# Second attention of a two-block kernel: negated scores with a running minimum, softmax sums of the moba heads applied with the gate, the differential map built over its first sum, separate value buffers

### What is the reference?

```python
def moba(q, k, v, slopes):      # 8 heads of 64, q and k normalised per head
    s = q @ k.T * 64 ** -0.5 - slope * dist      # causal
    return softmax(s) @ v
def diff(q, k, v, lam, slopes): # 4 heads, two components of 64, v of 128
    p1, p2 = (softmax(q_i @ k_i.T * 64 ** -0.5 - slope * dist) for i in (1, 2))
    return (p1 - lam * p2) @ v
m_out = moba(mq, mk, mv) * silu(mg)
d_out = rms_norm(diff(dq, dk, dv), subln) * (1 - lambda_init) * silu(dg)
x = x + concat([m_out, d_out]) @ w_out
# slopes: 2^-1 ... 2^-8 for the moba heads, 2^-2, 2^-4, 2^-6, 2^-8 for the differential ones
```

### What does the change do?

- The gains of the queries and the slopes change sign, so scores and bias are negated; the row maximum becomes a row minimum, and the exponential takes scale -1 with that minimum as its bias. The step that negated the maxima goes. Each block of a map can be exponentiated as soon as its own minimum is there.
- The two heads of a moba chunk swap places, so that one bias map serves a differential head and the moba head after it.
- The maps of moba heads are transposed without division. The reciprocal sums are spread over 128 columns by DVE (`den_spread`), transposed by PE (`den_rows`), and multiplied into the gate (`gate_row`).
- The differential map is p1 - (lam d1 / d2) p2 with both unnormalised (`joined`), which is d1 times the map; since a norm follows, only its epsilon is scaled by d1 squared, which PE adds into the sum of squares by four matmuls (`square_sum`).
- Differential values get buffers of their own (`vd_hi`, `vd_lo`), so the zero gaps of the moba values are written once by POOL rather than four times by DVE.
- The last steps of the differential norm (`root`) and the order of DVE's program change.

```diff
...
 d_sq = place("d_sq", [P, T], F32, at["y_qk"] + 4 * T * 4)
-d_v = place("d_v", [P, T], F32, at["y_qk"] + 4 * T * 12)
 d_y = place("d_y", [P, T], F32, at["y_qk"])
+vd_hi = place("vd_hi", [P, TB, P], F32R, at["y_qk"] + 4 * T * 12)
+vd_lo = place("vd_lo", [P, TB, 2 * CONV], F32R, at["v2_tok"])
+d_v = place("d_v", [P, T], F32, at["y_qk"] + 4 * T * 13)
+rx_d = place("rx_d", [P, TB, P], F32, at["y_qk"] + 4 * T * 8)
+rx_m = place("rx_m", [P, TB, P], F32, at["y_qk"] + 4 * T * 5)
 gate_g = place("gate_g", [P, KC, T], F32, at["b_lo"])
...
-def value_parts(c, buf, src):
-    if is_diff(c):
-        return buf[:, :, 0:P], src
-    return (buf[:, :, :].rearrange("p b (h f) -> p b h f", f=64)[:, :, 0:3:2, :],
-            src.rearrange("p b (h f) -> p b h f", f=64))
+def half_of(c, head):
+    return head if is_diff(c) else 1 - head
+def kind_of(c):
+    return 0 if is_diff(c) else 1
+def chunk_values(c, buf):
+    j = chunk_of(c)
+    return buf[:, :, j * P:(j + 1) * P]
+def by_heads(buf):
+    return buf.rearrange("p b (h f) -> p b h f", f=64)
...
     def scores2(c, head):
-        rows = slice(64 * head, 64 * head + 64)
+        at_row = 64 * half_of(c, head)
+        rows = slice(at_row, at_row + 64)
         hd = 2 * c + head
...
     def transposes(c, head=0):
         tq = tq_of(c, head)
-        pe.wait_ge(p2_norm, tq + 1)
+        if is_diff(c):
+            pe.wait_ge(p2_joined, c // 2 + 1)
+            if c:
+                pe.wait_ge(row2_used, c // 2)
+        else:
+            pe.wait_ge(p2_exp, 2 * c + head + 1)
         if tq:
...
     def values2(c, head=0):
         tq = tq_of(c, head)
-        cols = slice(64 * head, 64 * head + P)
+        at_col = 64 * half_of(c, head)
+        if is_diff(c):
+            v_hi2, v_lo2 = vd_hi, chunk_values(c, vd_lo)
+        else:
+            v_hi2, v_lo2 = v2_hi[:, :, at_col:at_col + P], v2_lo[:, :, at_col:at_col + P]
         if head == 0:
...
             if not is_diff(c):
-                pe.wait_ge(gap_zeroed, c // 2 + 1)
-            if c:
-                pe.wait_ge(out_read, c)
+                pe.wait_ge(gap_zeroed, 2)
+                pe.wait_ge(dvar_ready, c // 2 + 1)
+            elif c:
+                pe.wait_ge(out_read, c // 2)
         pe.wait_ge(ptl_ready, tq + 1)
...
             w = slice(P_COL[j], P_COL[j] + width)
-            mm = products(ps[:, OUT_BANK, j * P:T], v2_hi[:, j, cols], v2_lo[:, j, cols],
+            mm = products(ps[:, OUT_BANK, j * P:T], v_hi2[:, j, :], v_lo2[:, j, :],
                           pt_hi[:, w], pt_lo[:, w], first=j == 0 and head == 0)
         mm.then_inc(av2_ready, 1)
+    def den_rows(c):
+        pe.wait_ge(rx_ready, c + 1)
+        pe.wait_ge(ptl_ready, tq_of(c, 1) + 1)
+        for b in range(TB):
+            mm = pe.transpose(ps[:, PT_BANK, b * P:(b + 1) * P], rx_m[:, b, :], ident[:, :])
+        mm.then_inc(row2_ready, 1)
     def gate_half(c, half):
...
     def square_sum(c):
         pe.wait_ge(dsq_ready, c // 2 + 1)
-        pe.matmul(ps[:, OUT_BANK, :], ones[:, :], d_sq[:, :], start=True, stop=True).then_inc(dss_ready, 1)
+        pe.wait_ge(rx_ready, c + 1)
+        pe.matmul(ps[:, OUT_BANK, :], ones[:, :], d_sq[:, :], start=True, stop=False, skip_group_check=True)
+        for b in range(TB):
+            mm = pe.matmul(ps[:, OUT_BANK, b * P:(b + 1) * P], rx_d[:, b, :], ident[:, :], start=False,
+                           stop=b == TB - 1, skip_group_check=True)
+        mm.then_inc(dss_ready, 1)
     def out_chunks(t, first, last):
...
             out_chunks(1, 0, KC - 2)
+        den_rows(c + 1)
         values2(c + 1, 1)
...
     out_chunks(1, KC - 2, KC)
-    pe.wait_ge(out_read, KC)
+    pe.wait_ge(out_read, KC // 2)
     for t in range(2, KC):
...
     def stage_v2(c):
         act.wait_ge(tile_drained, CREDIT + T_V2 + (4 if is_diff(c) else 8))
-        if c:
-            act.wait_ge(av2_ready, tq_of(c))
-        j = chunk_of(c)
-        dst, src = value_parts(c, v2_hi, v2_tok[:, :, j * P:(j + 1) * P])
-        act.activation(dst, src, ACT.Copy).then_inc(v2_hi_ready, 1)
+        if c == 0:
+            act.wait_ge(qk2_lo, 2)
+        if c > 1:
+            act.wait_ge(av2_ready, tq_of(c - 2, 1) + 1 if not is_diff(c) else tq_of(c - 2) + 1)
+        src = chunk_values(c, v2_tok)
+        if is_diff(c):
+            act.activation(vd_hi[:, :, :], src, ACT.Copy).then_inc(v2_hi_ready, 1)
+        else:
+            act.activation(by_heads(v2_hi[:, :, :])[:, :, 0:3:2, :], by_heads(src), ACT.Copy).then_inc(v2_hi_ready, 1)
     def exponentials(c, head):
-        act.wait_ge(max_ready, 2 * c + head + 1)
-        for b in (3, 2, 0, 1):
+        for n, b in enumerate((3, 2, 0, 1)):
+            act.wait_ge(s2_biased, 4 * (2 * c + head) + n + 1)
             w = slice(S_COL[b], S_COL[b] + (b + 1) * P)
-            e = act.activation(s2[:, head, w], s2[:, head, w], ACT.Exp,
-                               bias=neg_max[:, head, b:b + 1], accum_out=den[:, head, b:b + 1])
+            e = act.activation(s2[:, head, w], s2[:, head, w], ACT.Exp, scale=-1.0,
+                               bias=smax[:, head, b:b + 1], accum_out=den[:, kind_of(c), half_of(c, head), b:b + 1])
         e.then_inc(p2_exp, 1)
     def high_probs(c, head=0):
...
         split_unit(U_V2 + n)
-    stage_v2(0)
     stage_qk2(0)
...
     split_unit(U_V2 + 7)
+    stage_v2(0)
     split_unit(U_G2)
...
         up_pairs(i, range(4))
-    ts(small[:, 5:6], col("moba_q"), 0.125, ALU.mult)
-    ts(small[:, 6:7], col("diff_q"), 0.125, ALU.mult)
+    ts(small[:, 5:6], col("moba_q"), -0.125, ALU.mult)
+    ts(small[:, 6:7], col("diff_q"), -0.125, ALU.mult)
     ts(small[:, 7:8], col("subln"), 1.0 - LAMBDA_INIT, ALU.mult)
...
     def slopes(c, head=0):
-        n = 16 + c // 2 if is_diff(c) else 8 + 2 * (c // 2) + head
+        n = 9 + c if is_diff(c) else 7 + c
         if 2 * c + head:
...
             dve.tensor_tensor_reduce(out=s2[:, head, w], in0=psf[:, S_BANK * 512 + w.start:S_BANK * 512 + w.stop],
-                                     in1=bias_h[:, (3 - b) * P:T], scale=1.0, scalar=-3.0e38,
-                                     op0=ALU.add, op1=ALU.max,
+                                     in1=bias_h[:, (3 - b) * P:T], scale=1.0, scalar=3.0e38,
+                                     op0=ALU.add, op1=ALU.min,
                                      accum_out=smax[:, head, b:b + 1]).then_inc(s2_biased, 1)
-        dve.wait_ge(s2_biased, 4 * (hd + 1))
-        ts(neg_max[:, head, :], smax[:, head, :], -1.0, ALU.mult).then_inc(max_ready, 1)
-    def normalised(c, head):
-        dve.wait_ge(p2_exp, 2 * c + head + 1)
-        V.do(dve.reciprocal(rden[:, head, :], den[:, head, :]))
+    def joined(c):
+        dve.wait_ge(p2_exp, 2 * c + 2)
+        V.do(dve.reciprocal(rden[:, :], den[:, 0, 1, :]))
         V.wait()
-        if is_diff(c) and head:
-            V.do(ts(rden[:, 1, :], rden[:, 1, :], small[:, 4:5], ALU.mult))
-            V.wait()
+        V.do(dve.scalar_tensor_tensor(out=fac[:, :], in0=rden[:, :], scalar=small[:, 4:5], in1=den[:, 0, 0, :],
+                                      op0=ALU.mult, op1=ALU.mult))
+        V.wait()
         for b in (3, 2, 0, 1):
             w = slice(S_COL[b], S_COL[b] + (b + 1) * P)
-            r = rden[:, head, b:b + 1]
-            if not is_diff(c):
-                x = ts(s2[:, head, w], s2[:, head, w], r, ALU.mult)
-            elif head == 0:
-                V.do(ts(s2[:, 0, w], s2[:, 0, w], r, ALU.mult))
-            else:
-                x = dve.scalar_tensor_tensor(out=s2[:, 0, w], in0=s2[:, 1, w], scalar=r, in1=s2[:, 0, w],
-                                             op0=ALU.mult, op1=ALU.add)
-        if not is_diff(c) or head:
-            x.then_inc(p2_norm, 1)
+            x = dve.scalar_tensor_tensor(out=s2[:, 0, w], in0=s2[:, 1, w], scalar=fac[:, b:b + 1], in1=s2[:, 0, w],
+                                         op0=ALU.mult, op1=ALU.add)
+        x.then_inc(p2_joined, 1)
+    def den_small(c):
+        dve.wait_ge(p2_exp, 2 * c + 2)
+        if is_diff(c):
+            V.do(dve.scalar_tensor_tensor(out=den[:, 0, 0, :], in0=den[:, 0, 0, :], scalar=P * EPS, in1=den[:, 0, 0, :],
+                                          op0=ALU.mult, op1=ALU.mult))
+        else:
+            V.do(dve.reciprocal(den[:, 1, :, :], den[:, 1, :, :]))
+    def den_spread(c):
+        V.wait()
+        dve.wait_ge(qk2_lo, 4 if is_diff(c) else 6)
+        if is_diff(c):
+            r = den[:, 0, 0, :].rearrange("p (b o) -> p b o", o=1).to_broadcast([P, TB, P])
+            dve.tensor_copy(rx_d[:, :, :], r).then_inc(rx_ready, 1)
+        else:
+            r = den[:, 1, :, :].rearrange("p h (b o) -> p b h o", o=1).to_broadcast([P, TB, 2, 64])
+            dve.tensor_copy(by_heads(rx_m[:, :, :]), r).then_inc(rx_ready, 1)
     def low_probs(c, head=0):
...
     def gated(c):
-        dve.wait_ge(gate_act, c + 1)
+        dve.wait_ge(row2_used, c // 2 + 1)
         dve.wait_ge(av2_ready, tq_of(c, 1) + 1)
...
```

(77 more changed lines are left out.)

### What does the profiler show before the change?

One profiled execution on the slowest core, in us unless ns is written; L12 is line 12 of the kernel. 1 busy time (PEld: TensorE's weight loads), 2 busy tenths in 40 slices (PEclk: granted clock), 3 DMA queues, 4 the chain that ended last, 5 costly groups with the idle time before them and its releaser, 6 DMA issues.

```text
span 1125.4 us, 13320 instructions
## 1 busy us (share of the span) xinstructions
PE 1070.3 (95%) x4850; PEld 873.2 (78%) x4850; DVE 543.8 (48%) x863; ACT 448.3 (40%) x646; POOL 510.3 (45%) x302
## 2 busy tenths in 40 slices
PE   6899999999999899999999999989999889898978
PEld 5688787888888778888888888878885777777757
DVE  5599763653362655343343300036212358989531
ACT  5222336788552433322233322233322235667421
POOL 3344454934334424444444464452442435648343
PEclk9899999999999999999999999999999999989989
DMA  6222221122142212222223233331231211101021
GB/s 213 75 94 94 75 94 56 38 66 67 56 169 93 94 54 92 97 93 93 93 97 108 94 99 106 112 121 48 76 100 50 75 57 38 38 19 38 19 84 48
DMA packets 25964, 91.02 MB, mean 81 GB/s; under 512 B 3008, under 2 KB 3136, under 8 KB 25792
## 3 DMA queue, kind: packets, MB, share of 16 engines
q1 hardware_dynamic: 25920, 90.42, 24.0%
HBM read 88.31 MB, written 2.10 MB: 80 GB/s over the span
## 4 chain that ended last, share of the span: by engine, by line
PE 85%; DVE 7%; issue 4%; POOL 2%; ACT 1%; DMA 0%; SPq 0%; DVEq 0%; ACTq 0%; POOLq 0%
PE ps L384 27%; PE ps L385 26%; PE ps L386 26%; PE ps L669 1%; PE ps L722 1%; PE ps L513 1%; DVE s L1252 1%; POOL w_lo L1768 1%; DVE s L1667 1%; PE ps L507 1%; PE ps L421 1%; DVE s L1644 1%; DVE att L1715 1%; DVE pt_lo L1260 0%; DVE v_tok L1252 0%
## 5 line engine op out<-in xcount | busy, mean ns | idle before, releaser
L1768 POOL TENSOR_TENSOR w_lo<-w_raw,w_hi 128x1024 fp32r<-128x1024 f32 x155 | 369.9, 2388 | 521.1 <-ACT w_hi L833 478.5
L833 ACT ACTIVATE w_hi<-w_raw 128x1024 fp32r<-128x1024 f32 (+1 forms) x151 | 157.9, 1046 | 359.4 <-PE ps L386 358.8
L384 PE MATMUL ps<-a_hi,w_hi 128*128 128x512 f32 x496 | 202.0, 407 | 22.3 <-POOL w_lo L1768 8.5
L385 PE MATMUL ps<-a_lo,w_hi 128*128 128x512 f32 x496 | 197.6, 398 | 0.0
L386 PE MATMUL ps<-a_hi,w_lo 128*128 128x512 f32 x496 | 197.5, 398 | 0.0
L384 PE MATMUL ps<-b_hi,w_hi 128*128 128x512 f32 x432 | 170.6, 395 | 12.0 <-issue 8.6
L385 PE MATMUL ps<-b_lo,w_hi 128*128 128x512 f32 x432 | 169.4, 392 | 0.0
L386 PE MATMUL ps<-b_hi,w_lo 128*128 128x512 f32 x432 | 169.3, 392 | 0.0
L384 PEld LDWEIGHTS ps<-a_hi,w_hi 128*128 128x128 f32 x496 | 96.1, 194 | 45.4 <-issue 16.7
L386 PEld LDWEIGHTS ps<-a_hi,w_lo 128*128 128x128 f32 x496 | 95.8, 193 | 21.1
L385 PEld LDWEIGHTS ps<-a_lo,w_hi 128*128 128x128 f32 x496 | 96.1, 194 | 19.4 <-issue 0.2
(11 more groups left out here) (288 smaller groups left out, 1695.3 us busy)
## 6 DMA issues: line engine op xcount, KB each, us to landing
w_raw<-weights SPq DMA_DIRECT2D x159, 512.0 KB, 3.2
resid<-x_t SPq DMA_DIRECT2D x8, 256.0 KB, 5.3
resid<-x_t SPq DMA_DIRECT2D x1, 2048.0 KB, 9.5
out_t<-out_sb SPq DMA_DIRECT2D x8, 256.0 KB, 2.0
w_raw<-weights SPq DMA_DIRECT2D x2, 256.0 KB, 4.5
vec<-vecs SPq DMA_DIRECT2D x1, 220.0 KB, 8.7
vec<-vecs SPq DMA_DIRECT2D x1, 4.0 KB, 1.8
```

The lines of the kernel that those rows point to most:

```text
L384: pe.matmul(out, s_hi, m_hi, start=first, stop=False, skip_group_check=True)
L385: pe.matmul(out, s_hi, m_lo, start=False, stop=False, skip_group_check=True)
L833: act.activation(w_hi[:, k % 2, 0:width], w_raw[:, k, 0:width], ACT.Copy).then_inc(hi_ready, 1)
L1768: pool.tensor_tensor(w_lo[:, k % 2, 0:width], w_raw[:, k, 0:width], w_hi[:, k % 2, 0:width].bitcast(F32), ALU.subtract).then_inc(lo_ready, 1)
```

### How long did it take before?

| | |
|---|---|
| median of 3 runs | 1129.59 us |
| profiled execution | 1127.81 us |
| its span in the profile | 1125.4 us |
| busy share of the span | PE 95%, DVE 48%, ACT 40%, POOL 45% |
| chain of work that ended last | PE 85%, DVE 7%, issue 4%, POOL 2%, ACT 1% |
| second attention in the trace | from about 909 us (first bias map) to 1081 us (last gated output) |

### Faster or slower?

Run time went up by 0.82%.

The changed kernel took 1138.61 us (median of 12 runs) beside 1128.74 us of the kernel before (12 runs next to them): ratio 1.0082, 95% interval 1.0065 to 1.0099, so about 9.3 us or 0.8% slower. Its profiled execution took 1136.19 us, with a span of 1134.2 us.

What follows compares the result with a forecast made beforehand. PE was taken to set the end of the attention stretch, with DVE almost a second bottleneck. Idle time -8, clock -5 and PE work +5.2 us gave about -8 us, so 1121.5 us, range 1112 to 1131.

Steps and rivals of the forecast that it cites:

- half of PE's idle time was to go when DVE had less to do: Attention stretch: with DVE relieved, half of PE's 15.4 us idle time goes, -8 us.
- the clock that would come with it: Attention stretch: half of the roughly 10 us lost to PE's granted clock of 0.93 goes too, -5 us.
- near 30: Attention stretch: DVE loses near 30 of its 121 us, as divisions and negated maxima go and about 10 us return.
- the 4.95 us in one chunk: Differential map: its wait for the combination stays; that took 4.95 us in one chunk while POOL was busy.
- The term for PE's added work: Attention, on PE's path: four transposes 0.44 us, added sums of squares about 0.86 us; four times 1.3 gives +5.2 us.
- The strongest rival named in the forecast: Attention: PE's waits hang on exponential, combination, split; 2 us go, 5.2 us work comes, 1133 us; slower by over 0.2%: 0.13.

### Why was the prediction wrong?

The forecast was 1121.5 us, 0.7% faster, with 1112 to 1131 us as the range; the kernel took 1138.61 us, 0.8% slower. (The terms of its sum give -7.8 us, which is 1121.8.)

**The step that failed: half of PE's idle time was to go when DVE had less to do.** The forecast put 8 us on that, from 15.4 us of idle time in the attention's stretch, and 5 us on the clock that would come with it. DVE's load did fall about as forecast, from 121.55 to 95.65 us against "near 30" less. But PE's idle time went only from 15.4 to 14.9 us, and the granted clock from 0.93 to 0.95. From the value copy on DVE with which the attention's loop begins to the end of the kernel PE stood idle 27.3 us in both kernels. The gain stayed away for the second cause below, and the main cause, for which the forecast put nothing down, made the kernel slower. The spans of the two traces differ by 8.8 us: 6.9 us of that lie in the stage of the main cause, before the loop, and 1.6 us behind it.

**The main cause of the slowdown, that the forecast did not have at all: one moved copy.** The change places ACT's copy of chunk 0's values behind the split of a weight unit, V2+7, and that split waits until PE has ended unit V2+5. POOL's program asks for that copy before it makes the low part of the unit before, V2+6, so POOL stood 13.5 us, and PE 5.05 us, for weights whose high part had long been ready. Behind the gap PE's first nine matmuls followed each other at about 0.43 us instead of 0.23, with a mean granted clock of 0.54, nearly all at the lower level of 1.2 GHz. In the traces this stage lost 6.9 us. With POOL's step put behind the weights the changed kernel fell from a ratio of 1.0082 to 1.0018, 7.2 us. The same copy moved in the kernel before, and nothing else, made it slower by 0.86% (0.57 to 1.15%), as much as the whole change. The diff shows the move in two lines.

**The second cause, for which the gain stayed away: DVE's combination of the two differential maps came up against POOL.** The 4.0 us for which PE had waited for split maps went. But the combination now ran while POOL was multiplying and splitting. It took 4.95 us in three chunks (2, 4 and 6) rather than in one, and 4.00 us in chunk 0 (elsewhere before 1.94 us), and PE's waits for it rose from 4.5 to 10.0 us. With POOL held in those three chunks until the combination was done, it took 1.94 us again and the changed kernel became 8.2 us faster (ratio 1.0009, 0.9990 to 1.0028). Of that the trace shows 4.8 us as PE's waits for the combination; that edit also put POOL's gate ahead of its product, and with that order alone, which left POOL idle for part of the combination (2.97 us), the kernel became 6.8 us faster. The forecast had seen the 4.95 us in one chunk and said that POOL was busy then, but took it as given instead of asking in which chunks it would come next. In the kernel before, DVE came to the combination of chunks 2 and 4 3.6 us after the exponentials, when POOL had just finished: on the way an earlier step of DVE had met POOL and taken 2.95 us instead of 0.75; in the changed kernel it came 0.5 us after them, while POOL was still at work.

On this point the Trainium skill has a rule in "SBUF — State Buffer", section "Who interferes with whom": a DVE instruction that reads two inputs from SBUF contends with a GpSimd instruction that reads SBUF, and the one that starts second blocks until the first has finished. The traces agree. With POOL idle throughout, the combination took 1.94 us, with one POOL instruction of 1.29 us in its last part 2.97 us, and with POOL busy almost throughout 4.95 us; in the middle case the 256-column block that met POOL took 1.50 us, longer than the 384-column one with 0.61 us.

**The term for PE's added work was sized right, but not all of it was shown to lie on the path.** Forecast: 0.86 us for the added sums of squares and 0.44 us for the transposes, for each of four chunk pairs. In the chain of the changed kernel they took 0.89 and 0.44 us. But without most of that work (4.9 us by these figures) the kernel became only about 1 us faster, with overlapping intervals, and PE's wait for the combination grew by 1.1 us. So part of it filled a wait, and how much it costs in a kernel without that wait was not measured.

**The strongest rival named in the forecast, 1133 us, had half of the mechanism.** It said that PE's waits hang on exponential, combination and split rather than on DVE's load. The combination did become the wait that ends last. The split did not: its 4.0 us vanished. And the rival too left out the moved copy.

**What is left with both collisions taken out.** With POOL's value step behind the weights and POOL held until the combination, the changed kernel took 1120.79 us, ratio 0.9931 (0.9901 to 0.9962). That this is near the forecast's 1121.5 us is no proof of its sum: it is another kernel, and from the value copy to the end PE's idle time is 22.5 us there against 27.3 in the kernel before, 4.8 us less and not 8. In that trace PE still waits 1.74 us for the combination in each of chunks 2, 4 and 6 though it takes only 1.94 us, in all 5.2 us against 4.5 before. Nor is the whole 0.7% shown to be the lighter DVE's: holding POOL may also shorten the kernel before, whose combination took 4.95 us in chunk 6, and that was not tested.

### What carries over to other kernels?

For each line of a diff that moves a step within one engine's program, ask what now stands ahead of it, what that waits for, and which other engine's next step asks for its result: a copy of 0.62 us cost some 7 us because two programs in fixed order put weights behind it. When an engine gets faster, its remaining steps come at other times; look up what each of its neighbours on the same memory does at the new time, and price a step by the longest duration that the trace shows for it until that is known.

### What did the runs show of the hardware?

A combination of two SBUF maps on DVE (1280 columns in four blocks) took 1.94 us beside an idle POOL, 2.97 us when its last block met one POOL instruction, and 4.95 us beside a POOL that worked on. Where its first block (512 columns) met a POOL weight split of 2.36 us, that block took 2.82 us instead of 0.75 and the whole 4.00 us. POOL's instructions were stretched too: the product of gate and sigmoid took 1.47 us beside the combination and 1.27 us when POOL had been held until after it.

A wait of 5.05 us cost PE more than itself: with the lower clock on the nine matmuls behind it (0.43 us apart instead of 0.23) the stage lost 6.9 us.
